# First inputs fetched ahead of the tables, and other ends for the layers, in a two-block network on one core

## The edit

- Start: SyncE fetches `X` by token tiles, then the first 256 columns of the first weight item, then the rest. ScalarE asks only for the identity at first, and for masks and tables after the first columns have landed; GpSimd asks for the small weights after the second tile of `X`. TensorE turns `X` tile by tile and starts the first projection when the first columns are there. The small matmuls on the tables move into the second projection.
- Ends of layers: the last matmuls are put in another order, so that the sum of tile 0 is complete while more matmuls of tile 1 are left: in `pe_second`, `pe_mixer` and `pe_dense` (the last four hidden chunks are applied to tile 0 first and to tile 1 after all of them). VectorE takes the first block's sums by halves. VectorE's steps for tile 0 stand ahead of its wait for tile 1.
- Ring: `YMT` lies in slot 6 alone; slots 4 and 5 are free when `YMT` has been written, slot 6 later, and the order of the slots in the dense stage and in the experts follows this.
- Scan: the score blocks of the two directions are issued in turn over column groups. ScalarE's order in the second layer changes, with its function tables fetched at other places.

The diff, cut to its core:

```diff
+        def slot_order():
+
+            a, b, c, d = [(items[-1][1] + 1 + j) % MIX_SLOTS for j in range(MIX_SLOTS)]
+            return [a, b, 4, 5, c, 6, d]
...
-        next_mixer = (items[-1][1] + 1) % MIX_SLOTS
-        TURN_SLOT = [(next_mixer + j) % MIX_SLOTS for j in range(MIX_SLOTS)] + list(range(MIX_SLOTS, SLOTS))
-        last_in = {slot: max(n for n, i in enumerate(items) if i[1] == slot) for slot in range(MIX_SLOTS)}
+        TURN_SLOT = slot_order()
+        last_in = {slot: max(n for n, i in enumerate(items) if i[1] == slot) for slot in range(SLOTS)}
...
-            for d in range(2):
-                S_ = PSB[:, D_BANK, S * d:S * d + S]
-                for T, span in ((G_T[d][0], CHUNK), (G_T[d][1], 2 * CHUNK)):
+            for level, span in ((0, CHUNK), (1, 2 * CHUNK)):
+                for pair in range(S // (2 * span)):
+                    for d in range(2):
+                        S_, T = PSB[:, D_BANK, S * d:S * d + S], G_T[d][level]
...
-            dve.scalar_tensor_tensor(x, x, ALPHA, PSA[:, t, :], ALU.mult, ALU.add)
-            if first:
-                first()
-            dve.drain()
             for hf in range(2):
-                dve.bn_stats(st[:, 6 * hf:6 * hf + 6], X[:, t, 512 * hf:512 * hf + 512])
-            if second:
-                second()
+                cols = slice(512 * hf, 512 * hf + 512)
+                if t == 0:
+                    need(dve, "out_half")
+                e = dve.scalar_tensor_tensor(X[:, t, cols], X[:, t, cols], ALPHA, PSA[:, t, cols], ALU.mult, ALU.add)
+                if layer and t and hf:
+                    e.then_inc(sem("sums_taken"), 1)
+                dve.drain()
+                dve.bn_stats(st[:, 6 * hf:6 * hf + 6], X[:, t, cols])
...
-            pe.wait_ge(sem("x_and_tables"), 32)
-            pe_turn(pe, X, KC, "x")
-            pe.wait_ge(sem("turned_taken"), KC // 2)
-            project_features(pe, AB_Q)
-
-            pe.wait_ge(sem("bias_tables"), 48)
-            pe.matmul(PSB[0:A_HEADS, 3, :], rel_sb[:, :], hot_sb, start=True, stop=True).then_inc(sem("bias_row"), 1)
-            pe.wait_ge(sem("consts"), 16 * N_CONST)
-            for c in range(KC):
-                r = 32 * (c % 4)
-                mm = pe.matmul(PSB[r:r + 32, 2, 0:S], lr_w[:, c, :], HT[:, c, :], start=(c < 4), stop=(c >= 4))
-            mm.then_inc(sem("lr_done"), 1)
-            project_features(pe, AB_K)
+            for t in range(NT):
+                pe.wait_ge(sem(f"x_loaded{t}"), 32 - 16 * t)
+                for hf in range(2):
+                    for c in range(4):
+                        mm = pe.transpose(PSB[:, 2 * t + hf, P * c:P * c + P], X[:, t, 512 * hf + P * c:512 * hf + P * c + P], ident)
+                    mm.then_inc(sem("turned"), 1)
+            turns["pe"] = 4
+            pe.wait_ge(sem("turned_taken"), 4)
+            pe.wait_ge(sem("first_columns"), 16)
+            project_features(pe, AB_Q, lambda j: wait_item(pe, AB_Q) if j == 1 else None, loaded=True)
+
+            def tables(j):
+                if j != 1:
+                    return
+                pe.wait_ge(sem("bias_tables"), 80)
+                pe.matmul(PSB[0:A_HEADS, 3, :], rel_sb[:, :], hot_sb, start=True, stop=True).then_inc(sem("bias_row"), 1)
+                pe.wait_ge(sem("consts"), 16 * len(consts))
+                for c in range(KC):
+                    r = 32 * (c % 4)
+                    mm = pe.matmul(PSB[r:r + 32, 2, 0:S], lr_w[:, c, :], HT[:, c, :], start=(c < 4), stop=(c >= 4))
+                mm.then_inc(sem("lr_done"), 1)
+
+            project_features(pe, AB_K, tables)
...
-            act.dma_start(CF[:, :], const_f).then_inc(sem("x_and_tables"), 16)
-            act.dma_start(PROJ[:, 0:M_BYTES], const_m).then_inc(sem("masks_loaded"), 16)
-            for dst, src in ((hot_sb, const_hot), (rel_sb[:, :], I["rel_bias"]), (times_sb, const_times)):
+            act.dma_start(ident, const_f[:, C_ID:C_ID + P]).then_inc(sem("x_loaded0"), 16)
+            act.wait_ge(sem("x_loaded0"), 32)
+            act.activation(root[:, 0:1], ident[:, 0:1], ACT.Copy)
+            first_rows(act, 0, 1)
+            first_rows(act, 1, 1)
+            act.wait_ge(sem("first_columns"), 16)
+            for dst, src in ((hot_sb, const_hot), (rel_sb[:, :], I["rel_bias"]), (times_sb, const_times), (mask_sb, const_m),
+                             (CF[:, C_ID + P:C_FLOATS], const_f[:, C_ID + P:C_FLOATS])):
                 act.dma_start(dst, src).then_inc(sem("bias_tables"), 16)
-            act.wait_ge(sem("masks_kept"), 1)
             take(act, AB_Q, ab_q, cols=S, tokens=False)
             act.wait_ge(sem("lr_done"), 1)
-            act.wait_ge(sem("consts"), 16 * N_CONST)
+            act.activation(lrT, PSB[:, 2, 0:S], ACT.Copy).then_inc(sem("lr_taken"), 1)
...
-                pe.wait_ge(sem("y_ready"), 3 + g)
-                pe_turn_pair(pe, Y3, 4 * g)
+            pe.wait_ge(sem("y_ready"), 4)
+            pe_turn_pair(pe, Y3, 0)
             need(pe, "modulated")
-            for g in range(2):
-                pe_out_item(pe, C_OUT[g], YT4[g], first=(g == 0), between=lambda j: scan(2, 4 * g + j))
+            pe_turn_from(pe, Y3, 4)
+            turn = turns["pe"]
+
+            def scan_begun(j):
+                if j == 0:
+                    pe.wait_ge(sem("turned_taken"), turn)
+                scan(2, j)
+
+            pe_out_item(pe, C_OUT[0], YT4[0], first=True, between=scan_begun)
+            wait_item(pe, C_OUT[1])
+            for hf in range(2):
+                pe_out_part(pe, C_OUT[1], YT4[1], 0, hf, range(4))
+                scan(2, 4 + hf)
+            pe_out_part(pe, C_OUT[1], YT4[1], 1, 0, range(4))
             pe.wait_ge(sem("y_ready"), 5)
             pe_turn_from(pe, Y3, 8)
+            pe_out_part(pe, C_OUT[1], YT4[1], 1, 1, range(0, 2))
+            wait_item(pe, C_OUT[2])
             pe.wait_ge(sem("turned_taken"), turns["pe"])
-            pe_out_item(pe, C_OUT[2], YT4[2], last=True)
+            for hf in range(2):
+                pe_out_part(pe, C_OUT[2], YT4[2], 0, hf, range(4), True).then_inc(sem("out_half"), 1)
+            pe_out_part(pe, C_OUT[1], YT4[1], 1, 1, range(2, 4)).then_inc(sem("item_used"), 1)
+            for hf in range(2):
+                mm = pe_out_part(pe, C_OUT[2], YT4[2], 1, hf, range(4), True)
+            mm.then_inc(sem("item_used"), 1)
...
-                act_gla_exp(act, 1 + g, 1.0)
-                take(act, C_GROUP[g][3], c_v)
+                for hh in range(2):
+                    for d in range(2):
+                        act_exp(act, 1 + g, d, 1.0, hh)
+                    if hh == (g > 0):
+                        take(act, C_GROUP[g][3], c_v)
+                act.activation(root[:, 0:1], ident[:, 0:1], ACT.Silu)
                 if g:
                     act.wait_ge(sem("y_ready"), 2 + g)
                 take(act, C_GROUP[g][4], c_gate, func=ACT.Silu)
-            for g in range(2):
-                take_pair_turn(act, YT4[g])
...
-        YMT = SCR[:, 7168:9216].rearrange("p (c t) -> p c t", c=8)
+        YMT = SCR[:, 8192:10240].rearrange("p (c t) -> p c t", c=8)
...
+            def out(n, t, hf):
+                W = view(L["out"][n])
+                for c in range(4):
+                    mm = pe.matmul(PSA[:, t, 512 * hf:512 * hf + 512], YMT[:, 4 * n + c, P * t:P * t + P],
+                                   W[:, c, 512 * hf:512 * hf + 512], start=(n == 0 and c == 0), stop=(n == 1 and c == 3))
+                return mm
+
             project_halves(pe, L["mg"][3], join)
-            for n in range(2):
-                wait_item(pe, L["out"][n])
-                W = view(L["out"][n])
-                need(pe, "ymt_taken")
-                for t in range(NT):
-                    if n == 0 and t == 1:
-                        for b in range(2):
-                            pe.wait_ge(sem(f"half_taken{b}"), HALVES * (l + 1))
-                        mix_turn(1)
-                    for hf in range(2):
-                        for c in range(4):
-                            mm = pe.matmul(PSA[:, t, 512 * hf:512 * hf + 512], YMT[:, 4 * n + c, P * t:P * t + P],
-                                           W[:, c, 512 * hf:512 * hf + 512], start=(n == 0 and c == 0), stop=(n == 1 and c == 3))
-                    if n == 1 and t == 0:
-                        mm.then_inc(sem("mixed"), 1)
-                mm.then_inc(sem("item_used"), 1)
+            wait_item(pe, L["out"][0])
+            need(pe, "ymt_taken")
+            for hf in range(2):
+                out(0, 0, hf)
+            for b in range(2):
+                pe.wait_ge(sem(f"half_taken{b}"), HALVES * (l + 1))
+            mix_turn(1)
+            out(0, 1, 0)
+            wait_item(pe, L["out"][1])
+            need(pe, "ymt_taken")
+            out(1, 0, 0)
+            out(1, 0, 1).then_inc(sem("mixed"), 1)
+            out(0, 1, 1).then_inc(sem("item_used"), 1)
+            out(1, 1, 0)
```

(113 more changed lines are left out.)

59 lines of the change are left out of this document (31 added, 28 removed).

## What the kernel has to compute

```python
def first_block(x, ...):                       # two layers
    for layer in range(2):
        y = _mixer_ab(x, ...) if layer == 0 else _mixer_c(x, ...)
        x = _layer_norm(DEEPNORM_ALPHA * x + y, ln_gain[layer], ln_bias[layer])
    return x

def _mixer_ab(h, w_in, ...):                   # dilated attention, and a gated scan in both directions
    proj = h @ w_in                            # columns in order: qa, ka, va, qb, kb, vb, lr_f, lr_b, gate
    ...
    y = concatenate([oa, _head_rmsnorm(ob)]) * silu(gate)
    return y @ w_out

def _mixer_c(h, w_in, ...):                    # gated scan with 12 heads, in both directions
    q, f_f, f_b, i, gate = split(h @ w_in)
    o = bidirectional_gated_scan(silu(q), k_f, g_f, k_b, g_b, i)
    return (_head_rmsnorm(o) * silu(gate)) @ w_out

def second_block(x, c, ...):                   # two layers
    for l in range(2):
        sh_m, sc_m, g_m, sh_f, sc_f, g_f = split(silu(c) @ w_ada[l] + b_ada[l], 6)
        h = rms_norm(x, norm_mix[l]) * (1 + sc_m) + sh_m
        proj = h @ w_in[l]
        ...                                    # y_a: gated delta rule, y_b: sparse attention
        y = (gate_a * y_a + gate_b * y_b) @ w_out[l]
        x = x + g_m * y
        h = rms_norm(x, norm_ffn[l]) * (1 + sc_f) + sh_f
        f = swiglu(h, w1, w3, w2) if l == 0 else moe_ffn(h, w_router, w1, w3, w2)   # 8 experts, 2 of them for each token
        x = x + g_f * f
    return x
```

## Where the time went without the edit

| what | value |
|---|---|
| time, median of 3 runs | 2384.31 us (2382.44 to 2386.05) |
| profiled execution, its own time | 2383.62 us |
| span of that execution | 2381.8 us |
| TensorE matmuls busy | 2269.9 us, 95% |
| VectorE busy | 732.8 us, 31% |
| ScalarE busy | 453.4 us, 19% |
| bytes moved by DMA | 586.57 MB, 246 GB/s in the mean |
| DMA rate in the last 15 of 40 slices | 312 to 412 GB/s, near 405 in most |
| expert weights | 332 issues of 1024 KB |
| chain of waits that ended last | TensorE 84%, VectorE 5%, ScalarE 3%, DMA 3% |

### Profiler output for the unedited kernel

How to read it: one execution, slowest core, us unless ns; L and a number is a source line. 1 busy time by engine, 2 the same in 40 slices (tenths; PEclk the granted TensorE clock), 3 DMA queues, 4 the chain that set the end, 5 groups by cost and what they waited for, 6 DMA issues and landing times.

```text
span 2381.8 us, 33760 instructions
## 1 busy us (share of the span) xinstructions
PE 2269.9 (95%) x14374; PEld 1309.8 (55%) x14374; DVE 732.8 (31%) x1700; ACT 453.4 (19%) x905; POOL 49.2 (2%) x70
## 2 busy tenths in 40 slices
PE   7999999999999999999999989999999999999977
PEld 5755766856674457777677644543343344443322
DVE  2582666234654324342146452210010000000000
ACT  1322425523413320000132241200000010000000
POOL 3400000000000000000000000000000000000000
PEclk9999999999999999999999999999999999999999
DMA  8954754333232157575322323899999999999998
GB/s 283 217 202 150 257 205 170 132 115 106 73 110 106 71 200 281 216 282 186 142 65 82 143 71 114 312 409 404 405 409 409 401 409 409 399 395 362 409 407 334
DMA packets 213301, 586.57 MB, mean 246 GB/s; under 512 B 17472, under 2 KB 19600, under 8 KB 213152
## 3 DMA queue, kind: packets, MB, share of 16 engines
q1 hardware_dynamic: 209264, 577.07, 65.0%
q0 software_dynamic: 3488, 6.01, 1.4%
q10 hardware_dynamic: 400, 1.34, 0.2%
HBM read 583.33 MB, written 1.06 MB: 245 GB/s over the span
## 4 chain that ended last, share of the span: by engine, by line
PE 84%; DVE 5%; ACT 3%; DMA 3%; SPq 2%; issue 1%; DVEq 1%; ACTq 0%
PE PSB L2877 15%; PE PSA L387 10%; PE PSA L402 9%; PE PSB L2757 8%; PE PSA L2921 7%; PE PSB L2889 4%; PE PSA L2720 4%; PE PSA L808 3%; PE PSA L2095 2%; PE PSA L1958 2%; PE PSA L2940 2%; DMA RING<-in_w_moe 2%; PE PSA L420 2%; SPq L3250 1%; PE PSB L2069 1%
## 5 line engine op out<-in xcount | busy, mean ns | idle before, releaser
L2877 PE MATMUL PSB<-RING,Y 128*64 128x512 f32 x1792 | 406.0, 596 | 21.8 <-DMA RING<-in_w_moe 11.9
L387 PE MATMUL PSA<-RING,HT 128*128 128x512 f32 (+1 forms) x704 | 301.6, 582 | 0.0
L2877 PEld LDWEIGHTS PSB<-RING,Y 128*64 128x64 f32 x1792 | 127.3, 137 | 248.5 <-issue 224.6
L402 PE MATMUL PSA<-HT,RING 128*128 128x256 f32 x1024 | 230.9, 384 | 10.8 <-DMA RING<-in_w_in_ab 6.5
L2921 PE MATMUL PSA<-RING,ROW 128*64 128x512 f32 x896 | 203.6, 608 | 16.9 <-issue 16.5
L402 PEld LDWEIGHTS PSA<-HT,RING 128*128 128x128 f32 x1024 | 194.6, 192 | 41.0 <-issue 15.2
L387 PEld LDWEIGHTS PSA<-RING,HT 128*128 128x128 f32 x704 | 131.5, 191 | 140.9 <-issue 135.9
L3085 DVE TENSOR_TENSOR PROJ<-PROJ,PSB 128x512 f32<-128x512 f32 x28 | 18.2, 685 | 547.9 <-PE PSB L2877 547.9
L2757 PE MATMUL PSB<-HT,RING 128*128 128x256 f32 x832 | 183.8, 379 | 0.0
L2757 PEld LDWEIGHTS PSB<-HT,RING 128*128 128x128 f32 x832 | 158.1, 190 | 32.6 <-issue 12.4
L2921 PEld LDWEIGHTS PSA<-RING,ROW 128*64 128x64 f32 x896 | 65.3, 140 | 142.3 <-issue 140.7
(11 more groups left out here) (476 smaller groups left out, 2296.6 us busy)
## 6 DMA issues: line engine op xcount, KB each, us to landing
RING<-in_w_moe SPq DMA_DIRECT2D x332, 1024.0 KB, 15.3
RING<-in_w_ada SPq DMA_DIRECT2D x24, 2048.0 KB, 11.2
RING<-in_w_dense SPq DMA_DIRECT2D x21, 2048.0 KB, 12.0
RING<-in_w_in SPq DMA_DIRECT2D x20, 2048.0 KB, 7.8
RING<-in_w_in_c SPq DMA_DIRECT2D x15, 2048.0 KB, 8.0
RING<-in_w_in_ab SPq DMA_DIRECT2D x10, 2048.0 KB, 16.5
RING<-in_w_out SPq DMA_DIRECT2D x4, 2048.0 KB, 7.6
RING<-in_w_out_ab SPq DMA_DIRECT2D x3, 2048.0 KB, 8.0
```

The source lines that it names most:

```text
L387: mm = pe.matmul(PSA[:, lane[k], 512 * t:512 * t + cols], HT[:, c, P * t:P * t + P], W[:, c, 0:cols], start=(c == 0), stop=(c == KC - 1))
L402: mm = pe.matmul(PSA[:, lane[k], S * j:S * j + S], W[:, c, P * j:P * j + P], HT[:, c, :], start=(c == 0), stop=(c == KC - 1))
L2877: mm = pe.matmul(WIDE_BANKS[i][WIDE * which:WIDE * which + WIDE, :], HTG[:, c, WIDE * which:WIDE * which + WIDE], W[which][:, c - per * kh ...
```

## Measured

The kernel now needs 1.7% less time.

The changed kernel takes 2344.66 us, median of 4 runs (2343.23 to 2345.80), beside 2385.18 us for the kernel before on the same chip: a ratio of 0.9831, 95% interval 0.9814 to 0.9848. The span went from 2381.8 to 2342.8 us.

The account below looks back on a forecast made before the run. TensorE was taken to bound the kernel up to the experts, with the DMA queues as second bound in the experts. The terms 9 + 6 + 2 + 2 + 3 = 22 us gave 2363 us, between 2353 and 2374 us in 8 of 10 cases.

Parts of the forecast that it names:

- the start: Kernel start: X, identity and 1 MB of first columns come first, first projection at about 10 us; 9 us gained.
- ends of layers: Entries of layers: matmuls behind tile 0, 0.45 us each, fill TensorE's 10.8 us wait for VectorE's diagonal; about 6 us saved.
- ScalarE's order: A projection waiting 3.2 us for a drained bank: ScalarE's order takes perhaps 2 us of that.
- the end of the first block: The first block's ends: another 2 us gained, counted apart from the 6 us at entries of layers.
- The experts: Just before the experts: earlier transfers worth 10 us, but the ring full soon after; 3 us counted.
- The change removes no matmul of size; it fills idle time: Whole kernel: TensorE bounds it up to the experts, and the gain comes from filling its idle time; 22 us in sum.
- Two slots opened earlier let 4 MB start there: Just before the experts, where queues move only 106 GB/s: two slots opened earlier let 4 MB start; 3 us counted.
- The feared late tables: Second projection: late tables and small weights hold TensorE over 25 us, about 2390 us; slower by over 0.2% had chance 0.03.

## Review

### Why the prediction was right in direction and short by half

The main cause of the 40.5 us is no single one. In the two profiled executions, which are 39.0 us apart, five terms carry it: the start 11.1 us, two ends of layers 11.3 us, the scan blocks 9.8 us, a mixer's clock 3.8 us and ScalarE's order 3.0 us; the end of the first block adds 0.8 us, and the second layer and the experts take 0.8 us back. The prediction failed at two steps above all. It put the new order of the scan's matmuls at nothing, which gave 9.8 us. And at the ends of layers it priced a matmul moved behind tile 0 at half of what one takes, and put VectorE's wait for tile 1 and the slow clock behind a wait at nothing, so that two of the ends gave 11.3 us in place of some 4.5 us. The experts, forecast at 3 us with nothing measured, went the other way.

- **The start (forecast 9 us, measured 11.1 us).** That the first rows and columns ahead of the tables would start the first projection near 10 us was right: 9.50 us in place of 20.40 us. The gain then stayed, since TensorE did not wait for the late tables. A new wait of 1.24 us for the second item was the price, and the clock paid for it: behind the old wait the granted clock was 0.73 in the mean of 6.6 us and the first 64 records took 15.80 us, now it is 1.00 and they take 14.08 us. With the tables and small weights asked for at once again and all else as changed, the first projection began at 16.68 us, the next form of it 8.1 us later than in the changed kernel and 3.0 us sooner than before, and the kernel took 2350.5 us in place of 2344.7 us. So most of the gain is the delay of the small fetches; the other 3.0 us are left to the tiles and the half item, which no run put back.
- **"The change removes no matmul of size; it fills idle time" failed.** The new order of the scan's score matmuls was priced at nothing, because TensorE counted as busy there. A block of 12 narrow matmuls fell from 1.32 to 0.71 us, 16 times, 9.8 us. With the old order alone put back the blocks took 1.32 us again and the kernel 2355.7 us, 11.1 us more, of which 3.2 us were lost in a mixer with the same code, at a clock that fell there by chance. The cause is not that the column groups take turns: with the matmuls ordered by width only and each direction by itself within a width, the block took 0.73 us. By the starts of single records, 0.28 us are two changes fewer between 32, 64 and 128 columns of weights (the old order had five in a block, the new one three), and 0.32 us are column groups that now stand in one stretch and run side by side, where one direction alone used half of them.
- **The ends of layers (forecast 6 us, and 2 us more at the first block's; measured 11.3 us at two of them and 0.8 us at the first block's).** The prediction counted idle time by matmuls moved behind tile 0, at 0.45 us each: 1.8 us for a mixer, 2.7 us for the dense stage. But 0.45 us is one record, and a matmul there is two (112 matmuls of the down projection, 224 records): six are 5.2 us, more than the wait of 4.17 us in the dense stage, which vanished whole. With two matmuls behind tile 0 in place of eight there, the wait was 4.17 us again, the 16 records of tile 0's turn took 3.76 us in place of 1.95 us, and the kernel 4.6 us longer. At the end of layer 0's mixer the wait of 3.33 us vanished for another reason. Eight matmuls, 6.9 us, stood behind tile 0's sum already, but VectorE waited 4.5 us for tile 1's sum before it made tile 0's diagonal, by which TensorE turns that tile; from sum to diagonal it was 9.7 us and is now 5.4 us. That is read from the traces, and no run put this order back alone. At layer 1's mixer another 1.8 us were forecast, but TensorE had no such wait there, and the lead did not grow. The clock was not counted at all: behind each of the three waits it fell to 1.2 GHz (granted clock 0.50 to 0.66 in the mean of 5 us), and the 16 records behind them took 2.81 to 3.75 us in place of 1.95 us. At the end of the first block the old wait of 3.27 us went too, but TensorE then stood for 2.7 us ahead of the first projection, the clock fell behind that, and 0.8 us was won.
- **ScalarE's order (forecast 2 us, measured 3.0 us).** The wait of 3.2 us on a PSUM bank that ScalarE had not yet drained vanished with the slow clock behind it (16 records 5.38 to 3.62 us), 5.1 us, and two waits of 1.2 us near 500 us another 2.3 us. VectorE's chain then came late for the second scan block: 2.5 us of new wait and a slow clock again, 4.4 us given back. That these waits went because of ScalarE's order is argued from what released them; no run put it back.
- **A mixer whose order in the middle is unchanged gained 3.8 us.** Forecast: nothing. The waits are alike (2.81 us in both ahead of one turn), but the clock fell behind them before (granted clock 0.96 from 720 to 765 us and again from 765 to 846 us) and not after (1.00 in both stretches). This is luck in good part. The same stretch of this mixer took 245.9 us before and 242.1 us in the changed kernel, but 242.8 us in four of the six other kernels with the same mixer, and 243.3 and 245.2 us in the last two, as the clock fell there once, twice or three times.
- **The experts (forecast 3 us, measured nothing).** "Two slots opened earlier let 4 MB start there" was right: 314 GB/s where there had been 106. But the first matmul of the experts waited 1.1 us for ScalarE and not for weights, before and after, and in the 22 us ahead of it the queues slowed from 383 to 193 GB/s; over both stretches they moved 10.2 MB before and 10.5 MB after. From there on queues and TensorE ran in the same step as before, and the lead was 39.3 us at the start of the experts and 39.0 at the end. That the ring was full in time anyway is argued from this.

The feared late tables did not come about.

### What to carry to other kernels

A busy TensorE can still be slow: look at the time of groups of narrow matmuls against their count, and order them so that the width of the weights changes as seldom as possible and all column groups of one width stand together; the order within one width hardly matters. Before pricing a matmul from a row of the profile, check how many records one leaves: here two, and the price was half. When TensorE waits for another engine, look whether that engine waits for something it does not need yet, before moving matmuls. Price a wait like those here, of 3.2 to 4.2 us on TensorE, as idle time plus the slow clock behind it, about 2 us more. When the first matmul waits for data, delay the small fetches until the first large ones have landed, and do not count on earlier prefetch where the ring is full in time anyway.

### What the runs showed of the hardware that was not expected

- Records of matmuls with 32 columns of weights start 1 to 46 ns apart, also when the same column group is used twice in a row, but 126 to 152 ns pass in the starts at a change of width from 32 to 64 or from 64 to 32 or 128, and 205 ns from 128 to 32.
- One stretch of four 64-wide records in one half spans 224 ns, one of eight in both halves 230 ns, and eight 32-wide records in two column groups 122 ns, sixteen in four groups 141 ns. Within what must be one group the starts are 32 ns (32-wide) and 58 ns (64-wide) apart behind the first; the groups run side by side, and a later group's first matmul does not wait for an earlier group's second.
- 1.25 MB of tables and some 0.4 MB of small weights, asked for together with the first weights, delayed those by 6.8 us, though their bytes are worth 4.5 us at 370 GB/s, and did not delay `X`, which was asked for first.
- After waits of the same length (2.81 us in both kernels) the clock once fell and once did not. With the same mixer in seven kernels, one stretch of it took 242.1 to 245.2 us for this reason. Differences of up to 3 us between two profiled kernels can be of that kind.
